# A decoder block with mixture of experts on eight cores: cross-attention, out-projection and last stage in another order, expert blocks of 128 and 64 rows

## Chip, cores, metric

One Trainium2 chip, all eight cores. Each core runs the same program on half a sequence (2048 of the 16384 tokens); nothing is exchanged between cores. The time is that of the slowest core, in device microseconds. The engines are TensorE (PE), VectorE (DVE), ScalarE (ACT), GpSimd (POOL) and SyncE (SP, which only issues DMAs here); POOL issues the DMAs that cast or gather.

## What is computed

One decoder block with two sublayers, cut to what matters here:

```python
# token mixing: three branches, gated, one out-projection, LayerNorm
p = softmax(q @ k.T * 128 ** -0.5)          # 4 heads, 256 memory rows
y_xa = p @ v
y_pool = pooled(u, windows 2, 4, 8, 16) @ w_pool_grp * pool_scale
merged = g0 * (y_pool @ w_br_pool) + g1 * (y_ret @ w_br_ret) + g2 * (y_xa @ w_br_xa)
x = layer_norm(ALPHA * x + merged @ w_out)
# channel mixing: best group of 4, then 2 of its 8 experts per token
act = silu(t @ w_gate[e]) * (t @ w_up[e])   # 1024 -> 256
out = sum over both experts of weight * (act @ w_down[e])   # 256 -> 1024
x = layer_norm(ALPHA * x + out)
```

There are 32 experts. A core's 2048 tokens make 4096 assignments, 128 per expert on average; which expert a token goes to is known only on the chip.

## The kernel before, in words

A core works on 16 tiles of 128 tokens, stage after stage. Each engine has its own program, a loop over tiles written out by hand, and waits on semaphores with constant counts; what is late on one engine holds everything behind it there.

- **Up to about 447 us** (retention, first merge, memory keys and values): not touched.
- **Cross-attention with pooling, 447 to 592 us** (`pe_xa`, `act_xa`, `dve_xa`, `pool_pn`): per tile i the scores (PE), their maximum (DVE, L953), the exponential (ACT, L892), the reciprocal of its sum (DVE, L959), the normalisation `Pn` (POOL, L965), eight transposes and a copy `pT` (PE L826, DVE L971), the product with v (PE L835, ACT L921). In the same iterations runs the pooling branch: its projection (PE L852), a copy (ACT L906), window sums and the mean (DVE L982, L991), the group map (PE L862). `P`, `Pn` and `pT` have one buffer each, so the exponential of tile i waits for the normalisation of tile i-1. On DVE the pooling of tile i stands ahead of the reciprocal of tile i.
- **Second merge, 592 to 757 us**: dense matmuls, not touched. POOL issues 32 casts of expert weights from float32 to a bfloat16 copy `wb` in HBM there; 96 such casts are spread over the program.
- **Out-projection, 757 to 905 us** (`pe_out`, `act_out`, `dve_out`, `pool_out`): per tile 16 matmuls, residual sum (DVE L1189), statistics by `bn_stats`, root (ACT L1173), a small product `nmr` (DVE L1204), normalise (ACT L1175), times `lnw` (DVE L1184), plus `lnb` (POOL L1217), a bfloat16 part `hib` (ACT L1169), the rest `lob` (POOL L1213), both transposed, copied (both by ACT, L1159 and L1161) and multiplied by the router.
- **Routing lists, 905 to 957 us** (`dve_sort`): which rows go to which block, as index tables `ixt`, `iyt` and, for overflow blocks, the expert's rows in `idw`.
- **Experts, 957 to 1376 us** (`pe_moe` and its like): 63 units of 128 rows. Unit `s` is an expert's first 128 rows, its weights (1.5 MB) loaded by SP. Unit `d` is an overflow block; there are 31 of them, for the rows from an expert's 129th on, and its weights are gathered by POOL through `idw`. An index past the end moves nothing, so an unused overflow block costs its instructions and not its bytes. Per unit: a gather of 128 rows of `x1d` (POOL L1413, issued six units ahead), eight transposes (PE L1451), copy (DVE L1521), gate and up matmuls (PE L1461), SiLU and product (ACT L1502, DVE L1531), two transposes (PE L1469), down matmuls (PE L1480), two copies, a scatter of rows to `yd` (POOL L1420). Gathers, scatters and weight gathers share one software DMA queue (q0).
- **Last stage, 1376 us to the end** (`dve_final`, `act_final`, `pool_final`): per tile two loads, two weighted sums (DVE L1596, L1598), mean, square and root (ACT), a small product (DVE L1611), normalise (ACT L1586), times `lnw` (DVE L1606), plus `lnb` (POOL L1616), store.

## Time and profile before

| | us |
|---|---|
| median of 3 runs (1495.77 to 1509.78) | 1498.97 |
| the profiled execution | 1500.48 |
| its span, slowest core (2) | 1498.9 |
| spans of the other cores | 1477.1 to 1490.6 |

| engine | busy us | share |
|---|---|---|
| PE | 1011.1 | 67% |
| DVE | 690.7 | 46% |
| ACT | 481.9 | 32% |
| POOL | 488.0 | 33% |

The span is what the profile shows from the first to the last instruction of the slowest core; the execution's own time lies 1.6 us above it. A share over the whole span says little here, since the stages have different limits; each is read by itself. PEclk is the granted clock of TensorE, 1.00 being 2.4 GHz and 0.50 being 1.2 GHz. Packets of q0 and of SP's queue q1 took 57.3% and 19.1% of the time of the 16 DMA engines.

### The profile page before, as it was taken

How to read it: one execution, taken by the hardware profiler on the slowest of the kernel's cores; microseconds unless marked ns; L12 is line 12 of the kernel's file. 1: busy time of each engine (PE TensorE's matmuls, PEld its weight loads, DVE VectorE, ACT ScalarE, POOL GpSimd, SP SyncE). 2: the span in 40 equal slices, each digit the busy share in tenths (PEclk: the TensorE clock that was granted, in tenths of full speed). 3: DMA queues.
4: the chain of work that ended last, by engine and by line, in shares of the span. 5: the costliest groups of instructions: out<-in, count | busy, mean ns of one | idle time of the engine just before them, and what ended most of it. 6: DMA issues, size and time to landing. Idle time of an engine off the chain costs nothing.

```text
span 1498.9 us, 19389 instructions; the slowest of 8 cores (1477.1 to 1498.9 us)
## 1 busy us (share of the span) xinstructions
PE 1011.1 (67%) x5880; PEld 515.7 (34%) x5990; DVE 690.7 (46%) x1262; ACT 481.9 (32%) x922; POOL 488.0 (33%) x469
## 2 busy tenths in 40 slices
PE   4889999989997765999976662354554566675000
PEld 2444555544443332444433342222222233332000
DVE  4636777741214554444446665621221222323786
ACT  3624544541125443222224542021111122222442
POOL 1025666650002321110025451232333334442233
PEclk9999999999999976999998885587887888888555
DMA  9793699999999533899994212399999988995663
GB/s 142 124 139 53 99 116 112 110 112 142 142 121 131 90 63 75 115 111 112 118 212 149 85 57 85 82 277 261 273 280 264 285 234 227 235 257 186 237 244 120
DMA packets 62405, 235.12 MB, mean 157 GB/s; under 512 B 14880, under 2 KB 19616, under 8 KB 53216
## 3 DMA queue, kind: packets, MB, share of 16 engines
q0 software_dynamic: 42448, 142.48, 57.3%
q1 hardware_dynamic: 19856, 91.38, 19.1%
q8 instruction: 52, 0.85, 0.2%
q14 instruction: 49, 0.40, 0.1%
HBM read 308.89 MB, written 95.94 MB: 270 GB/s over the span
## 4 chain that ended last, share of the span: by engine, by line
PE 35%; DMA 20%; DVE 15%; ACT 9%; issue 9%; POOL 9%; DVEq 1%; another core or an unknown queue 0%; POOLq 0%; ACTq 0%; SPq 0%
DMA A<-x1d,ixt 18%; PE pb L1034 7%; PE pb L499 6%; PE pb L1461 4%; PE pb L1039 4%; PE pb L726 3%; PE pb L731 3%; POOL ACC L1217 2%; POOL M L701 2%; POOL ACC L965 2%; DVE ACC L982 2%; DVE small L1204 2%; ACT ACC L892 1%; DVE ACC L1598 1%; DVE ACC L1596 1%
## 5 line engine op out<-in xcount | busy, mean ns | idle before, releaser
L499 PE MATMUL pb<-RING,A 128*128 128x512 bf16 x744 | 169.0, 379 | 5.4 <-ACT lnw L427 1.7
L1451 PE MATMUL pb<-identb,A 128*128 128x128 bf16 x504 | 45.8, 244 | 150.9 <-DMA A<-x1d,ixt 150.8
L1641 POOL DMA_DIRECT2D wb<-w_exp x96 | 51.7, 540 | 239.8 <-DVE M L1070 143.4
L1521 DVE COPY A<-pb 128x1024 bf16<-128x1024 bf16 x63 | 43.2, 685 | 146.3 <-PE pb L1451 141.6
L499 PEld LDWEIGHTS pb<-RING,A 128*128 128x128 bf16 x768 | 73.6, 98 | 90.2 <-issue 9.4
L1531 DVE TENSOR_TENSOR A<-pb,A 128x256 bf16<-128x256 f32 x63 | 26.7, 425 | 156.9 <-ACT A L1502 151.1
L1451 PEld LDWEIGHTS pb<-identb,A 128*128 128x128 bf16 x504 | 37.1, 109 | 172.6 <-issue 165.5
L1461 PE MATMUL pb<-RING,A 128*128 128x512 bf16 x319 | 92.6, 436 | 5.4 <-issue 3.6
L1064 DVE TENSOR_TENSOR ACC<-pb,ACC 128x512 bf16<-128x512 f32 x64 | 44.3, 692 | 100.5 <-PE pb L1039 88.8
L1413 POOL DMA_INDIRECT A<-x1d,ixt x63 | 64.3, 1021 | 65.1 <-issue 64.2
L1050 ACT ACTIVATE ACC<-pb 128x512 f32<-128x512 f32 x64 | 38.2, 597 | 124.3 <-PE pb L1034 124.3
L1513 ACT COPY A<-pb 128x256 bf16<-128x256 bf16 x63 | 23.5, 373 | 167.1 <-PE pb L1469 164.2
L1420 POOL DMA_INDIRECT yd<-M,iyt x43 | 43.5, 1011 | 95.3 <-DVE M L1537 74.0
L691 POOL TENSOR_SCALAR lnb<-lnw 128x256 bf16<-128x256 f32 x64 | 59.8, 934 | 28.8 <-ACT lnw L427 19.7
L965 POOL TENSOR_TENSOR ACC<-ACC,small 128x1024 bf16<-128x1024 f32 x16 | 30.3, 1893 | 112.9 <-DVE small L959 112.9
L1039 PE MATMUL pb<-ACC,RING 128*128 128x512 bf16 x252 | 65.2, 379 | 0.2
L1502 ACT ACTIVATE A<-pb 128x256 f32<-128x256 f32 x63 | 24.2, 384 | 124.6 <-PE pb L1461 106.7
L1616 POOL TENSOR_TENSOR M<-M,lnb 128x1024 f32<-128x1024 f32 x16 | 37.4, 2339 | 79.4 <-DVE M L1606 79.4
L726 PE MATMUL pb<-A,ACC 128*128 128x512 bf16 x251 | 61.3, 385 | 2.0 <-ACT ACC L581 1.4
L1034 PE MATMUL pb<-A,RING 128*128 128x512 bf16 x249 | 61.1, 385 | 1.6 <-ACT ACC L921 1.2
L752 DVE TENSOR_TENSOR M<-pb,UN 128x512 bf16<-128x512 f32 x32 | 22.0, 691 | 85.1 <-PE pb L731 84.6
L1034 PE MATMUL pb<-A,ACC 128*128 128x512 bf16 x252 | 60.1, 379 | 0.2
(267 smaller groups left out, 2242.1 us busy)
## 6 DMA issues: line engine op xcount, KB each, us to landing
wb<-w_exp POOLq DMA_DIRECT2D x96, 512.0 KB, 17.2
RING<-wb SPq DMA_DIRECT2D x32, 1536.0 KB, 20.8
A<-yd SPq DMA_DIRECT2D x32, 512.0 KB, 4.4
RING<-w_early POOLq DMA_DIRECT2D x15, 1024.0 KB, 36.8
A<-x_own SPq DMA_DIRECT2D x16, 512.0 KB, 3.8
y_out<-M SPq DMA_DIRECT2D x16, 512.0 KB, 2.7
ACC<-w_early POOLq DMA_DIRECT2D x6, 1024.0 KB, 27.3
A<-x_ownT POOLq DMA_DIRECT2D x4, 1024.0 KB, 26.7
```

Of the source, the lines that this page charges most:

```text
L499: ins = e.matmul(PB[pr][:, hf * 512:(hf + 1) * 512], lhsT=xT[:, k, t * 128:(t + 1) * 128], rhs=wv[:, k, :], start=(k == 0), stop=(k == 7))
L691: ins = e.tensor_scalar(out=S_bf[t % 2][:, h, :], in0=S[:, h, :], scalar1=GAMC[h], scalar2=None, op0=ALU.mult)
L726: ins = e.matmul(bank(b), lhsT=w8(gn)[:, k, jc], rhs=xT[:, k, cols], start=(k == 0), stop=(k == 7))
L731: ins = e.matmul(bank(4 + b), lhsT=w8(bn)[:, k, jc], rhs=Z[:, k, cols], start=(k == 0), stop=(k == 7))
L965: e.tensor_tensor(out=h4(Pn), in0=P, in1=rs[i % 2].unsqueeze(2).broadcast_to([128, 4, 256]), op=ALU.mult).then_inc(s_pn, 1)
L1034: ins = e.matmul(bank(b), lhsT=w8(gn)[:, k, jc], rhs=xT[:, k, cols], start=(k == 0), stop=(k == 7))
L1039: ins = e.matmul(bank(4 + b), lhsT=w4(("wbp", "wbx")[br])[:, k, j * 128:(j + 1) * 128], rhs=(YP, YX)[br][:, k, cols], start=(k == 0), stop ...
L1064: e.tensor_tensor(out=tm[n % 4], in0=bank(4 + n % 4), in1=sig[n % 4], op=ALU.mult).then_inc(s_mm, 1)
L1413: e.indirect_dma_start(out=XG[u % NXG], out_offset=None, in_=x1d, in_offset=bass.IndirectOffsetOnAxis(ap=ixt[:, c:c + 1], axis=0), bounds_ ...
L1451: ins = e.transpose(out=tp6[:, k, :], in_=XG[u % NXG][:, k * 128:(k + 1) * 128], identity=identb[:])
L1461: ins = e.matmul(bank(u % 2), lhsT=XGT[u % 2][:, k, :], rhs=w[:, k * 512:(k + 1) * 512], start=(k == 0), stop=(k == 7))
L1641: e.dma_start(out=wb[rows, cols], in_=w_exp[rows, cols]).then_inc(s_wc[ei // 8], 16)
```

## The change

1. **Cross-attention.** `P`, `Pn` and `pT` get a second buffer (in `UN`), so a wait on them now means the tile two back. The transposes and the product with v of a tile come one iteration later (19 iterations instead of 18). On DVE the pooling of the tile before stands between maximum and reciprocal. The 16 halo columns of the pooling projection are computed for all four groups at once ahead of the loop (`pe_uh`, `act_uh`).
2. **Out-projection.** The mean comes from the accumulator of the residual sum, the variance from a Square with accumulator on ACT; `bn_stats` and `bn_aggr` go. `nmr` becomes an operation with one input tile. The addition of `lnb` moves from POOL to DVE, the copy `x1Tlo` from ACT to DVE. POOL keeps `lob`.
3. **Experts.** 192 fixed rows: an `s` unit of 128 for each expert and an `x` unit of 64 more. The `x` rows of two neighbouring experts share one gathered and transposed block of 128; both units multiply the whole block and keep their half of the rows, with the weights that the `s` unit has already brought. Overflow blocks begin at the 193rd row; there are 30. So there are 94 units in 78 blocks, in the order s, s, x, x, d, d for each pair of experts. Fixed weights have four places, overflow weights two. POOL clears `UN` once.
4. **Routing lists** for 78 columns instead of 63, with a third term.
5. **Last stage.** Normalisation, `lnw` and `lnb` are two operations with a tensor and a scalar on DVE; ACT's Identity, the small product and POOL's addition go.

```diff
+FIX = 192
+NDYN = 30
+NCOL = NEXP + NDYN + NEXP // 2
 BIGIDX = 16384
 GAMC = [float((1.0 - 2.0 ** (-5.0 - h)) ** C) for h in range(H)]
...
+        units, blocks = [], []
+        for q in range(NEXP // 2):
+            for ei in (2 * q, 2 * q + 1):
+                blocks.append(("s", ei))
+                units.append(("s", ei, len(blocks) - 1))
+            blocks.append(("x", q))
+            units += [("x", 2 * q, len(blocks) - 1), ("x", 2 * q + 1, len(blocks) - 1)]
+            for j in (2 * q, 2 * q + 1):
+                if j < NDYN:
+                    blocks.append(("d", j))
+                    units.append(("d", j, len(blocks) - 1))
+        NU, NB = len(units), len(blocks)
...
+        s_place = [RING[:, 6144:12288], RING[:, 18432:24576], RING[:, 12288:18432], RING[:, 0:6144]]
+        d_place = [Mb[:, 8192:14336], UN[:].bitcast(BF16)]
...
-        P = h4(acc_f32(XA0, 1024))
-        Pn = acc_bf16(XA0 + 4096, 1024)
-        pT = acc_bf16(XA0 + 6144, 1024).rearrange("p (q s) -> p q s", q=8)
+        P = [h4(acc_f32(XA0, 1024)), h4(UN[:, 0:1024])]
+        Pn = [acc_bf16(XA0 + 4096, 1024), UN[:, 2048:2560].bitcast(BF16)]
+        pT = [acc_bf16(XA0 + 6144, 1024).rearrange("p (q s) -> p q s", q=8), UN[:, 2560:3072].bitcast(BF16).rearrange("p (q s) -> p q s", q=8)]
...
-            for i in range(18):
+            pe_uh(e)
+            for i in range(19):
                 if i < 16:
                     pe_sc(e, i)
-                    if i + 4 < 16:
-                        pe_xq(e, i + 4)
+                if 2 <= i <= 17:
+                    pe_grp(e, i - 2)
+                if i + 4 < 16:
+                    pe_xq(e, i + 4)
+                if i < 16:
                     pe_pool(e, i)
-                if 1 <= i <= 16:
-                    pe_pt(e, i - 1)
-                if i >= 2:
-                    pe_pv(e, i - 2)
-                if 1 <= i <= 16:
-                    pe_grp(e, i - 1)
+                if 2 <= i <= 17:
+                    pe_pt(e, i - 2)
+                if i >= 3:
+                    pe_pv(e, i - 3)
...
-            if i > 0:
-                e.wait_ge(s_pn, i)
+            if i >= 2:
+                e.wait_ge(s_pn, i - 1)
...
+            for i in range(19):
...
                     act_exp(e, i)
                     if i + 4 < 16:
                         act_xq(e, i + 4)
+                if 2 <= i <= 17:
+                    act_yp(e, i - 2)
+                if i >= 3:
+                    act_yx(e, i - 3)
                 if 1 <= i <= 16:
                     act_tail(e, i - 1)
                 if i < 16:
                     act_pool(e, i)
-                if 1 <= i <= 16:
-                    act_yp(e, i - 1)
-                if i >= 2:
-                    act_yx(e, i - 2)
...
-            if i > 0:
-                e.wait_ge(s_pt, i)
-            e.tensor_tensor(out=h4(Pn), in0=P, in1=rs[i % 2].unsqueeze(2).broadcast_to([128, 4, 256]), op=ALU.mult).then_inc(s_pn, 1)
+            if i >= 2:
+                e.wait_ge(s_pt, i - 1)
+            e.tensor_tensor(out=h4(Pn[i % 2]), in0=P[i % 2], in1=rs[i % 2].unsqueeze(2).broadcast_to([128, 4, 256]), op=ALU.mult).then_inc(s_pn, 1)
...
                     dve_max(e, i)
                 if 1 <= i <= 16:
-                    dve_pT(e, i - 1)
+                    dve_pool(e, i - 1)
                 if i < 16:
-                    dve_pool(e, i)
                     dve_rs(e, i)
+                if i >= 2:
+                    dve_pT(e, i - 2)
...
-                    e.wait_ge(s_tpl, t + 1)
-                    e.copy(out=x1Tlo[:], in_=tpl).then_inc(s_xlo, 1)
+                if s < NT:
+                    sm, nmean, ss, s1, r1, nmr = ln_small(s)
+                    e.wait_ge(s_nmean, s + 1)
+                    e.activation(out=sqo, in_=xo[s % 4], func=AF.Square, bias=nmean, accum_out=ss).then_inc(s_sq, 1)
+                    e.wait_ge(s_sq, s + 1)
+                    e.activation(out=s1, in_=ss, func=AF.Sqrt, scale=1.0 / D, bias=epsT[:, 0:1]).then_inc(s_s1, 1)
+                    e.wait_ge(s_nmr, s + 1)
+                    e.activation(out=xo[s % 4], in_=xo[s % 4], func=AF.Identity, scale=r1, bias=nmr).then_inc(s_nrm, 1)
...
+                t = s - 3
+                if 0 <= t < NT:
+                    e.wait_ge(s_tpl, t + 1)
+                    if t > 0:
+                        e.wait_ge(s_rt, t)
+                    e.tensor_copy(out=x1Tlo[:], in_=tpl).then_inc(s_xlo, 1)
+                if s < NT:
...
+                    e.scalar_tensor_tensor(out=xo[s % 4], in0=xo[s % 4], scalar=ALPHA, in1=PB[s % 2][:], op0=ALU.mult, op1=ALU.add,
+                                           accum_out=sm).then_inc(s_res, 1)
+                    e.wait_ge(s_res, s + 1)
+                    e.tensor_scalar(out=nmean, in0=sm, scalar1=-1.0 / D, scalar2=None, op0=ALU.mult).then_inc(s_nmean, 1)
...
+                if 0 <= t < NT:
                     e.tensor_tensor(out=xo[t % 4], in0=xo[t % 4], in1=lnw[:], op=ALU.mult).then_inc(s_lw, 1)
...
-                    for c in range(2):
-                        ins = e.bn_stats(out=st6[:, c, :], in_=xo[s % 4][:, c * 512:(c + 1) * 512])
-                    ins.then_inc(s_st6, 1)
-                    e.wait_ge(s_st6, s + 1)
-                    e.bn_aggr(out=mv1, in_=st6.rearrange("p c s -> p (c s)")).then_inc(s_mv1, 1)
...
-                    e.scalar_tensor_tensor(out=nmr, in0=mv1[:, 0:1], scalar=-1.0, in1=r1, op0=ALU.mult, op1=ALU.mult).then_inc(s_nmr, 1)
...
+                    e.tensor_scalar(out=nmr, in0=nmean, scalar1=r1, scalar2=None, op0=ALU.mult).then_inc(s_nmr, 1)
                 if 0 <= t < NT:
                     e.wait_ge(s_lw, t + 1)
                     e.tensor_tensor(out=ACC[:, t, :], in0=xo[t % 4], in1=lnb[:], op=ALU.add).then_inc(s_x1, 1)
+
+        def pool_out(e):
+            for t in range(NT):
+                e.wait_ge(s_hib, t + 1)
+                if t >= 2:
+                    e.wait_ge(s_tpl, t - 1)
+                e.tensor_tensor(out=lob[t % 2], in0=ACC[:, t, :], in1=hib[t % 4], op=ALU.subtract).then_inc(s_lob, 1)
...
+            e.scalar_tensor_tensor(out=ga, in0=rk3, scalar=128.0, in1=row3(xadd, 32), op0=ALU.is_ge, op1=ALU.mult)
+            e.tensor_tensor(out=gb, in0=rk3, in1=row3(e128, 32), op=ALU.add)
+            e.scalar_tensor_tensor(out=POS, in0=rk3, scalar=float(FIX), in1=row3(Dv, 32), op0=ALU.is_ge, op1=ALU.mult).then_inc(s_sort, 1)
+            e.wait_ge(s_sort, step())
+            e.tensor_tensor(out=ga, in0=ga, in1=gb, op=ALU.add).then_inc(s_sort, 1)
+            e.wait_ge(s_sort, step())
...
+        def pool_dyn(e, j):
+
+            if j >= NDYN:
                 return
-            if u >= PERIOD:
-                e.wait_ge(s_dn, u - PERIOD + 1)
-            j = units[u][1]
-            e.indirect_dma_start(out=exp_place[u % PERIOD], out_offset=None, in_=wb, in_offset=bass.IndirectOffsetOnAxis(ap=idw[:, j:j + 1], axis=0),
...
+        def sp_expert(e, ei):
+
             if ei % 8 == 0:
                 e.wait_ge(s_wc[ei // 8], 16 * 25)
-            if u >= PERIOD:
-                e.wait_ge(s_dn, u - PERIOD + 1)
-            e.dma_start(out=exp_place[u % PERIOD], in_=wb[ei * 128:(ei + 1) * 128, :]).then_inc(s_we[u % PERIOD], 16)
...
+            w, b = weights_of(u), units[u][2]
+            e.wait_ge(s_xgt, b + 1)
+            if units[u][0] != "x":
+                e.wait_ge(*landed_unit(u))
...
+                e.activation(out=sqf, in_=ACC[:, t, :], func=AF.Square, bias=nmean, accum_out=ss).then_inc(s_fact, 1)
+                e.wait_ge(s_fact, 2 * t + 1)
                 e.activation(out=sd, in_=ss, func=AF.Sqrt, scale=1.0 / D, bias=epsA).then_inc(s_fact, 1)
...
+                if i > 0:
+                    t = i - 1
                     o = ob[t % 4]
-                    e.wait_ge(s_fact, 3 * t + 3)
-                    e.tensor_tensor(out=o, in0=o, in1=lnw[:], op=ALU.mult).then_inc(s_fw, 1)
-                if i < NT:
-                    e.wait_ge(s_fact, 3 * i + 2)
-                    e.reciprocal(out=r_, in_=sd).then_inc(s_fd, 1)
-                    e.wait_ge(s_fd, 3 * i + 2)
-                    e.tensor_tensor(out=nm_, in0=nmean, in1=r_, op=ALU.mult).then_inc(s_fd, 1)
-
-        def pool_final(e):
-            for t in range(NT):
-                e.wait_ge(s_fw, t + 1)
-                e.tensor_tensor(out=ob[t % 4], in0=ob[t % 4], in1=lnb[:], op=ALU.add).then_inc(s_fb, 1)
+                    sm, nmean, ss, sd, r_ = f_sm(t)
+                    e.wait_ge(s_fd, t + 1)
+                    if t >= 4:
+                        e.wait_ge(s_st[t % 4], 64 + 16 * (t // 4))
+                    e.scalar_tensor_tensor(out=o, in0=ACC[:, t, :], scalar=nmean, in1=lnw[:], op0=ALU.add, op1=ALU.mult).then_inc(s_fw, 1)
+                    e.wait_ge(s_fact, 2 * t + 2)
+                    e.reciprocal(out=r_, in_=sd).then_inc(s_fw, 1)
+                    e.wait_ge(s_fw, 2 * t + 2)
+                    e.scalar_tensor_tensor(out=o, in0=o, scalar=r_, in1=lnb[:], op0=ALU.mult, op1=ALU.add).then_inc(s_fb, 1)
...
+            for b in range(3, 6):
+                pool_gather(e, b)
+
+            e.memset(UN[:], 0.0).then_inc(s_mk, 1)
+            e.wait_ge(s_mk, 3)
+            pool_dyn(e, 0)
+            pool_dyn(e, 1)
+            for b in range(NB + 1):
+                if b > 0 and blocks[b - 1][0] == "d":
+                    pool_dyn(e, blocks[b - 1][1] + 2)
+                if b + 6 < NB:
+                    pool_gather(e, b + 6)
+                if b > 0:
+                    pool_scatter(e, b - 1)
 
         def sp_prog(e):
```

DVE in cross-attention, one tile of the third pooling group (`pb1` the scores, `pb2` the transposes), before:

```order
L953 TENSOR_REDUCE small<-pb1 128x4
L971 COPY ACC<-pb2 128x1024
L982 TENSOR_TENSOR ACC<-ACC 128x527
L982 TENSOR_TENSOR ACC<-ACC 128x526
L991 SCALAR_TENSOR_TENSOR ACC<-ACC 128x512
L959 RECIPROCAL small<-small 128x4
```

and now:

```order
L983 TENSOR_REDUCE small<-pb1 128x4
L1012 TENSOR_TENSOR ACC<-ACC 128x527
L1012 TENSOR_TENSOR ACC<-ACC 128x526
L1021 SCALAR_TENSOR_TENSOR ACC<-ACC 128x512
L989 RECIPROCAL small<-small 128x4
L1001 COPY UN<-pb2 128x1024
```

The copy has moved behind the reciprocal and belongs to the tile two back; the pooling rows belong to the tile before.

DVE in the out-projection, one tile (`pb0`, `pb1` the projection, `pb2` the transposes, `pb3` the router), before:

```order
L1184 TENSOR_TENSOR A<-A,lnw 128x1024
L1189 SCALAR_TENSOR_TENSOR A<-A,pb1 128x1024
L1192 BN_STATS small<-A 128x6 x2
L1195 BN_AGGR small<-small 128x2
L1199 TENSOR_TENSOR gates<-pb3,br32 128x36
L1202 RECIPROCAL small<-small 128x1
L1204 SCALAR_TENSOR_TENSOR small<-small 128x1
```

and now:

```order
L1215 COPY x1Tlo<-pb2 128x1024
L1220 SCALAR_TENSOR_TENSOR A,small<-A,pb1 128x1024
L1223 TENSOR_SCALAR small<-small 128x1
L1229 TENSOR_TENSOR A<-A,lnw 128x1024
L1232 TENSOR_TENSOR gates<-pb3,br32 128x36
L1235 RECIPROCAL small<-small 128x1
L1237 TENSOR_SCALAR small<-small 128x1
L1240 TENSOR_TENSOR ACC<-A,lnb 128x1024
```

The copy and the addition are new on DVE; the statistics are gone from it.

PE in the expert stage (`pb0` gate and up, `pb1` and `pb2` down, `pb3` the transposes), two units before:

```order
L1461 MATMUL pb0<-RING,A 128x512 x8
L1480 MATMUL pb1<-M,A 128x512 x4
L1451 MATMUL pb3<-identb,A 128x128 x8
L1469 MATMUL pb3<-identb,A 128x128 x2
L1461 MATMUL pb0<-UN,A 128x512 x8
```

and now, the two `s` units of a pair and the first `x` unit:

```order
L1499 MATMUL pb0<-RING,A 128x512 x8
L1518 MATMUL pb2<-UN,A 128x512 x4
L1488 MATMUL pb3<-identb,A 128x128 x8
L1507 MATMUL pb3<-identb,A 128x128 x2
L1499 MATMUL pb0<-RING,A 128x512 x8
L1518 MATMUL pb1<-RING,A 128x512 x4
L1507 MATMUL pb3<-identb,A 128x128 x2
L1499 MATMUL pb0<-RING,A 128x512 x8
```

A unit keeps its 14 matmuls; the eight transposes of rows stand once for each block, so a pair of experts has them five times in six units.

## Rows read from the trace of the kernel before

**Rows 1.** Busy time by stage: us, PE, PEld, DVE, ACT, POOL busy, PEclk, DMA share, GB/s
```profile
447.00:592.00 145.00, 92.33 (x584) 49.72 (x592) 71.73 (x112) 66.55 (x206) 38.08 (x31) 0.84 0.59 87
...
757.00:905.00 148.00, 91.28 (x790) 53.02 (x801) 94.02 (x128) 65.35 (x77) 67.96 (x32) 0.86 0.41 123
...
957.00:1225.00 268.00, 140.21 (x749) 70.22 (x764) 61.32 (x113) 46.39 (x103) 90.60 (x90) 0.78 0.93 261
1225.00:1376.00 151.00, 106.18 (x612) 52.64 (x622) 47.41 (x86) 38.79 (x88) 68.08 (x68) 0.90 0.84 228
1376.00:1499.00 123.00, 0.00 (x0) 0.00 (x0) 87.87 (x112) 45.70 (x65) 38.24 (x17) 0.50 0.58 205
```

**Rows 2.** Groups by line in cross-attention: busy us, mean ns, idle before, releaser
```profile
L965 POOL TENSOR_TENSOR ACC<-ACC,small 128x1024 bf16<-128x1024 f32 x16 | 30.3, 1893 | 112.9 <-DVE small L959 112.9
...
L982 DVE TENSOR_TENSOR ACC<-ACC 128x527 f32<-128x527 f32 (+3 forms) x40 | 28.2, 706 | 22.5 <-ACT ACC L906 19.9
...
L953 DVE TENSOR_REDUCE small<-pb 128x4 f32<-128x1024 f32 x16 | 19.2, 1203 | 15.0 <-PE pb L816 14.6 <-issue 0.3
...
L971 DVE COPY ACC<-pb 128x1024 bf16<-128x1024 bf16 x16 | 11.1, 692 | 41.6 <-PE pb L835 39.7 <-PE pb L826 1.9
```

**Rows 3.** Timeline of POOL in cross-attention: start, us, what, idle before
```profile
457.13 1.89 POOL L965 TENSOR_TENSOR ACC<-ACC,small 128x1024 bf16<-128x1024 f32 x1 [21.59 <-DVE small L959]
...
584.07 1.89 POOL L965 TENSOR_TENSOR ACC<-ACC,small 128x1024 bf16<-128x1024 f32 x1 [6.74 <-DVE small L959]
```

**Rows 4.** Timeline of PE in one cross-attention tile
```profile
525.04 1.89 PE L804 MATMUL pb<-A,RING 128*128 128x512 bf16 x8
```

**Rows 5.** Timeline of the out-projection stage, one tile period
```profile
838.74 2.12 POOL L1213 TENSOR_TENSOR A<-ACC,A 128x1024 bf16<-128x1024 f32 x1 [1.50 <-ACT A L1169]
...
839.10 1.77 DVE L1204 SCALAR_TENSOR_TENSOR small<-small 128x1 f32<-128x1 f32 x1
...
842.31 1.23 DVE L1184 TENSOR_TENSOR A<-A,lnw 128x1024 f32<-128x1024 f32 x1 [1.44 <-ACT A L1175]
...
847.90 1.78 DVE L1204 SCALAR_TENSOR_TENSOR small<-small 128x1 f32<-128x1 f32 x1
```

**Rows 6.** Software DMA queue, 957 to 1225 us: packets, MB, share of engines
```profile
q0 software_dynamic: 10151, 45.45, 62.7%
```

**Rows 7.** The same queue, 1225 to 1376 us
```profile
q0 software_dynamic: 8278, 14.61, 41.7%
```

**Rows 8.** Waits, 957 to 1225 us: total, times, longest
```profile
PE pb L1451 <- DMA A<-x1d,ixt: 124.1, 21, 13.4
```

**Rows 9.** Waits, 1225 to 1376 us
```profile
PE pb L1451 <- DMA A<-x1d,ixt: 26.7, 7, 8.8
```

**Rows 10.** Timeline of PE in the expert stage
```profile
1265.63 1.01 PE L1451 MATMUL pb<-identb,A 128*128 128x128 bf16 x8 [8.15 <-DMA A<-x1d,ixt]
...
1365.09 1.89 PE L1461 MATMUL pb<-RING,A 128*128 128x512 bf16 x8
...
1368.70 1.89 PE L1461 MATMUL pb<-M,A 128*128 128x512 bf16 x8
```

**Rows 11.** Timeline of POOL in the expert stage
```profile
1242.29 1.01 POOL L1413 DMA_INDIRECT A<-x1d,ixt  x1 [0.30 <-issue]
```

**Rows 12.** Timeline of the last stage, two tiles and the last one
```profile
1427.31 1.27 DVE L1596 SCALAR_TENSOR_TENSOR ACC<-A,wk,ACC 128x1024 f32<-128x1024 f32 x1
...
1432.38 1.53 DVE L1611 TENSOR_TENSOR small<-small 128x1 f32<-128x1 f32 x1
1433.83 1.27 DVE L1596 SCALAR_TENSOR_TENSOR ACC<-A,wk,ACC 128x1024 f32<-128x1024 f32 x1
...
1487.71 2.34 POOL L1616 TENSOR_TENSOR M<-M,lnb 128x1024 f32<-128x1024 f32 x1 [1.30 <-DVE M L1606]
1487.86 3.26 DVE L1606 TENSOR_TENSOR M<-M,lnw 128x1024 f32<-128x1024 f32 x1 [0.30 <-ACT M L1586]
```

**Rows 13.** Groups by line while the routing lists are built
```profile
L1350 DVE TENSOR_SCALAR A<-iota_b,UN,cmisc 128x63 bf16<-128x63 bf16 x32 | 9.4, 294 | 0.0
```

272 lines of the change are left out of this document (119 added, 153 removed).

## The prediction, made before the changed kernel was run

> **What bounds the kernel now.** I read the table of stages first: 447 to 592 us cross-attention, 757 to 905 out-projection, 957 to 1376 experts, then the last stage [rows 1]. Two things are to be seen there. No stage that the change touches keeps an engine busy throughout, so each hangs on a chain or a transfer. And the expert stage has two halves: up to 1225 us the DMA engines are at 0.93 and move 261 GB/s, after it 0.84 and 228 GB/s.
>
> In the groups by line of cross-attention POOL's normalisation is idle for 112.9 us, always for the reciprocal [rows 2]: the tiles go round one loop over three engines. Its first and last starts, 457.13 and 584.07, give 8.46 us a tile [rows 3]. In the out-projection the small DVE product that a 1-column operand should make short takes 1.77 us, and ends as POOL's 2.12 us subtraction ends; tiles come every 8.80 us (839.10 to 847.90) [rows 5].
>
> In the expert stage TensorE waits 124.1 us for gathered rows before 1225 us and 26.7 us after [rows 8, 9]. The software queue carries 45.45 MB before and 14.61 MB after [rows 6, 7]. The difference is overflow weights. I evaluated the reference's routing on its own inputs: core 2 has 17 experts with more than 128 rows, the other cores 14 to 17, and no expert on any core has over 170. 17 blocks of 1.57 MB are 26.7 MB, and the remaining 18.7 MB fit the rows moved. So the first 17 overflow blocks load weights, and those that follow from 1225 us on are empty.
>
> **The change, part by part.**
>
> *Cross-attention.* With two buffers the loop of three engines opens, and the fullest engine sets the pace. TensorE: 92.33 us over 16 tiles is 5.8 us [rows 1], with four projections that stand ahead of the loop and part of it at a lower clock (0.84 on average); one projection of eight matmuls at full clock takes 1.89 us as shown, 1.73 from start to start [rows 4]. I take 5.5 us. DVE: maximum 1.20, copy 0.69, the mean over 512 float32 columns, taken at 0.7 as well, and one to four window sums of 0.71 [rows 2]; with gaps 3.7 us in the first pooling group, 6.2 in the fourth. There TensorE has no projection left, so DVE sets those four tiles. 11 x 5.5 + 4 x 6.2 = 85 us against 127: minus 42. The halo matmuls were in the loop and now stand ahead of it: plus 2. **Minus 40.** Bounds: nothing shortens below TensorE's 5.3 (minus 43); if the waits that remain cost 1.2 us a tile, minus 22. The transposes and the product come an iteration later, which costs one more short iteration at the end. POOL issues twelve casts and three weight loads in this stage; its DMA share of 0.59 in 145 us is 86 us [rows 1], still less than the 105 left, and what would not be done runs on beside the second merge.
>
> *Out-projection.* On DVE come the copy (0.69) and the addition, on the model of the multiply 1.23 [rows 2, 5]; the statistics go. Copy, residual, multiply, addition are 0.7 + 3 x 1.23 = 4.4 us; five small operations and eight gaps add 1.4, which makes 5.8. The one-input `nmr` no longer stands behind POOL. But two operations with two inputs in SBUF are left beside POOL's 2.12 us. What happens then is seen in the last stage: DVE's multiply by `lnw` starts at 1487.86, beside POOL's addition (1487.71, 2.34 us), and takes 3.26 us instead of 1.23 [rows 5, 12]. `lob` starts one cast (about 1.1 us) after the addition ends, so it covers the copy and the residual and the next multiply waits some 0.7 us: 6.5. TensorE has 91.28 / 16 = 5.7 us [rows 1] and must wait for the copy, now on DVE, before the router's product and the next projection: another 0.3, 6.8 us. 16 x (8.8 - 6.8): **minus 32.** Bounds: 5.8 a tile (minus 48), 7.8 (minus 16).
> The Trainium skill, SBUF — State Buffer, "SBUF: two separate sides", speaks against this move: DVE and GpSimd share a port pair as an exclusive lock, a GpSimd operation against a DVE one with two SBUF inputs, and whichever starts first keeps it for the whole instruction. By it a tile takes 6.5 us or more, without it 5.8; the row at 1487.86 agrees with the page.
>
> *Routing lists.* 64 comparisons grow from 63 to 78 columns; the wider one takes 294 ns now [rows 13]. With in proportion at most 24% more that is up to 4 us, at least 1; the third term is two passes over 512 columns and a small one, 1.5. **Plus 4.**
>
> *Experts.* All overflow loads vanish, 17 on core 2. Fixed loads, gathered rows and scattered rows stay. TensorE gets 94 units for 63. Undisturbed, a unit takes 3.61 us: 1365.09 to 1368.70 [rows 10]. That pair of starts has no row transposes in it and still takes as long as those with them, since the product of gate and up has to come back through ACT and DVE; so I take nothing off for the shared blocks. 94 x 3.61 = 339 us, and 15 us for the first gather and the last unit (1368.70 to 1376 is 7.3, the start taken alike): 354. Hidden beside it: POOL's issues, five gathers, five scatters and two weight gathers per pair of experts at 1.02 + 0.30 us [rows 11] = 15.8 us in 21.7 us; the clearing of `UN`, behind six gathers. If the cover went, POOL's queue would hold the gathers and TensorE would wait for rows.
> To that come stalls. The gather issued at 1242.29 was used at 1265.63, after 23 us [rows 10, 11]; it was wanted 11 us earlier at most. Now a gather is issued six blocks ahead, which in units is 7.2 instead of 6: from issue to use some 5.6 units, 20 us, against 4 units, 14 us. And no weights stand ahead of it in its queue. The rows after 1225 us lost 26.7 us in 27 blocks [rows 9]; I take a quarter of that rate, 0.23 us for each of 78 blocks: 18. Together 372 against 419: **minus 47.** Bounds: 354 (minus 65), and the full rate, 432 (plus 13).
>
> *Last stage.* A tile takes 6.52 us (1427.31 to 1433.83), with 1.53 us for the small product behind POOL [rows 12]. Now: four operations of 1.28 and two small ones, 5.65 us with gaps, and POOL idle: 16 x 0.87 = 14. At the end the blocked multiply, POOL's 2.34 and ACT's normalisation go, two DVE operations stay: 5. **Minus 19** (bounds 14 and 24).
>
> Sum: -40 - 32 + 4 - 47 - 19 = -134. The profiled execution took 1500.5 us: 1366. The median of the runs is 1.5 us lower: **1365 us**.
>
> **The rivals.**
> 1. *Everything at its better bound* (experts 354, out-projection 5.8 a tile, cross-attention 5.3): 1365 - 18 - 16 - 3 = 1328. For it: the longer lead of gathers; against: 23 us of latency seen without any overflow weights in flight. Chance 0.15.
> 2. *Rows decide the expert stage.* 261 GB/s over 268 us and 228 over 151 are 104.4 MB [rows 1]; without 26.7 there remain 77.7; at 228 GB/s they take 341 us, just what TensorE needs, and two chains at their limit disturb each other. With 1.0 us lost per block: 432, in all 1425. For it: the second half as it stands; against: each unit there moves 1.3 MB, now 0.8. Chance 0.2.
> 3. *Slower: a unit keeps today's pace of the quiet half.* 27 units in 151 us are 5.6 us. If that is a cost per unit (queue latency, a clock at 1.2 GHz after each wait: the transposes at 1265.63 took 1.01 us) and not per byte, 94 units take 526 + 15 = 541 us, 169 more than forecast: 1534. It decides from 5.2 us a unit on ((372 + 134 - 15) / 94). Against: 3.61 in the row above, in a stretch with all gathers landed. Chance 0.04.
> 4. *The tile stages give half*: a wait comes in place of the one removed, most likely DVE in its fixed order. 1365 + 36 = 1401. Chance 0.08.
> That the change doesn't do what it says, with overflow still loaded, is shut out by the counts above, which don't depend on the chip.
>
> **The numbers.** 0.53 for 1365. The range reaches halfway into rivals 1 and 2: 1328 to 1425. Within 1% of 1499 (about what a measurement can tell from no change) is 1484 to 1514; between rival 3 and the rest 0.02 falls there. Faster 0.94, slower 0.04.
>
> **What would show it.** Normalisation starts 5.5 us apart, 6.2 in the last four tiles; else the loop is still closed. `nmr` at 0.2 us, and the multiply by `lnw` in the out-projection above 1.3 us; if POOL is the one that waits instead, `lob` takes over 2.2. In the experts no 12288-byte rows in the software queue, granted clock above 0.95, units 3.6 us apart; a wait for gathered rows over 40 us in all would mean rival 2. The last stage under 105 us. I am wrong if the expert stage takes over 400 us.

## The result

The changed kernel takes 1418.05 us in the median of four runs (1415.01 to 1443.42), the kernel before 1502.7 (four runs, 1495.77 to 1509.78). The ratio is 0.943, 95% interval 0.9365 to 0.9495: faster by 85 us. In the run of 1443.42 us cores 4 and 5 were granted a clock of 0.87 instead of 0.91, and the ratio leaves it out. The forecast was 1365 us with a range of 1328 to 1425. The profiled execution took 1419.68 us; its slowest core is 3. Cores and clocks:

```profile
core 0: 1383.6 us, clock 0.918
...
core 3: 1418.1 us, clock 0.903
core 4: 1396.1 us, clock 0.906
```

By stages (from the first instruction of a stage to that of the next), slowest core against slowest core, 2 before and 3 after:

| stage | before, core 2 | after, core 3 | difference | forecast | after, all cores |
|---|---|---|---|---|---|
| cross-attention | 143.7 | 96.7 | -47 | -40 | 96.6 to 96.7 |
| out-projection and lists | 196.2 | 169.4 | -27 | -28 | 163.8 to 173.3 |
| experts | 420.7 | 436.9 | +16 | -47 | 405.5 to 438.4 |
| last stage | 120.8 | 98.4 | -22 | -19 | 97.6 to 100.1 |

What the second merge and the start differ by is 1 us. So three stages came out within a microsecond of the forecast or better, and the whole miss lies in the experts. The +16 compares slowest with slowest: before, the expert stage took 402 to 421 us over the cores, and cores 4 to 7 alone went from 405.5 to 413.4 us to 405.5 to 409.0, so for them it is a draw. Stretches of core 3 after, with the columns of [rows 1], in the order of the table:

```profile
446.00:542.00 96.00, 80.33 (x560) 46.45 (x560) 74.02 (x112) 67.49 (x206) 38.04 (x31) 0.93 1.00 121
713.00:830.00 117.00, 86.76 (x792) 48.22 (x792) 83.05 (x140) 73.59 (x94) 31.13 (x16) 0.91 0.53 153
883.00:1319.00 436.00, 344.78 (x1940) 163.11 (x1940) 150.64 (x275) 126.41 (x284) 191.19 (x187) 0.91 0.71 187
1319.00:1418.00 99.00, 0.00 (x0) 0.00 (x0) 84.43 (x112) 25.90 (x49) 0.00 (x0) 0.50 0.76 255
```

**Cross-attention.** POOL's timeline, which answers to [rows 3]: normalisations alternate between `ACC` and `UN`. They start 5.05 us apart on average up to 507.31, while projections remain, and 6.00 in the four tiles after it.

```profile
451.78 1.89 POOL L995 TENSOR_TENSOR ACC<-ACC,small 128x1024 bf16<-128x1024 f32 x1 [18.56 <-DVE small L989]
...
507.31 1.89 POOL L995 TENSOR_TENSOR UN<-UN,small 128x1024 bf16<-128x1024 f32 x1 [2.83 <-DVE small L989]
...
525.27 1.89 POOL L995 TENSOR_TENSOR ACC<-ACC,small 128x1024 bf16<-128x1024 f32 x1 [3.64 <-DVE small L989]
531.31 1.89 POOL L995 TENSOR_TENSOR UN<-UN,small 128x1024 bf16<-128x1024 f32 x1 [3.64 <-DVE small L989]
```

Two stretches of the loop show which engine is full: TensorE (second column) between 470 and 490 us, in the second pooling group; VectorE (fourth) nearly, between 490 and 512.8 us, in the third, with TensorE no longer busy throughout.

```profile
470.00:490.00 20.00, 20.00 (x152) 11.79 (x150) 16.69 (x26) 17.00 (x54) 9.63 (x8) 1.00 1.01 150
490.00:512.80 22.80, 20.25 (x156) 11.76 (x153) 20.17 (x31) 17.94 (x56) 9.86 (x9) 1.00 1.01 122
```

**Out-projection.** Groups by line (busy, mean ns, idle before). The small product (L1237) takes 0.214 us instead of [rows 5]'s 1.77; the multiply by `lnw` (L1229) 1.81 instead of 1.23.

```profile
L1229 DVE TENSOR_TENSOR A<-A,lnw 128x1024 f32<-128x1024 f32 x16 | 29.0, 1810 | 0.1
L1240 DVE TENSOR_TENSOR ACC<-A,lnb 128x1024 f32<-128x1024 f32 x16 | 21.4, 1337 | 0.0
L1237 DVE TENSOR_SCALAR small<-small 128x1 f32<-128x1 f32 x16 | 3.4, 214 | 1.7
L1247 POOL TENSOR_TENSOR A<-ACC,A 128x1024 bf16<-128x1024 f32 x16 | 34.1, 2129 | 87.7 <-ACT A L1206 87.7
```

**Experts, core 3.** A unit is counted from one SiLU (ACT L1541) to the next. Undisturbed it takes 3.61 us, as [rows 10] said. But once in six units it takes over 7. ScalarE's timeline there shows the gap, and nothing visible ends it ("remote"):

```profile
1115.47 0.37 ACT L1553 COPY A<-pb 128x256 bf16<-128x256 bf16 x1 [0.89 <-PE pb L1507]
1120.70 0.38 ACT L1541 ACTIVATE A<-pb 128x256 f32<-128x256 f32 x1 [4.85 <-remote]
```

TensorE's timeline of the same moment. Its twelve matmuls are on record as issued by 1117.5, in step; but in the packed trace the semaphore of the eight came at 1120.56, and that of the four after them at 1121.35, 0.79 us later, about what four matmuls take. Had only the message been late, the two would have come together; so I read that the array itself stood still. A start in this view is then no proof of work.

```profile
1114.71 1.89 PE L1499 MATMUL pb<-RING,A 128*128 128x512 bf16 x8
1116.43 1.03 PE L1518 MATMUL pb<-RING,A 128*128 128x512 bf16 x4
1121.93 0.27 PE L1507 MATMUL pb<-identb,A 128*128 128x128 bf16 x1 [4.47 <-DVE A L1573]
```

I call this a hold. It costs twice: behind it TensorE's clock is down at 1.2 GHz (0.50 in the second row), and the next unit takes 5.0 us instead of 3.6.

```profile
1118.00:1120.00 2.00, 0.00 (x0) 0.00 (x0) 0.00 (x0) 0.00 (x0) 1.46 (x2) 1.00 0.87 269
1122.00:1124.00 2.00, 2.00 (x7) 0.76 (x8) 0.28 (x1) 0.44 (x2) 0.94 (x1) 0.50 0.01 4
```

In POOL's timeline just ahead of it stand the two gathers of overflow weights (L1468), 3.84 us apart:

```profile
1111.01 1.02 POOL L1468 DMA_INDIRECT M<-wb,idw  x1 [1.59 <-PE pb L1488]
1112.30 1.00 POOL L1452 DMA_INDIRECT A<-x1d,ixt  x1 [0.27 <-issue]
1113.57 1.01 POOL L1459 DMA_INDIRECT yd<-M,iyt  x1 [0.27 <-issue]
1114.85 1.02 POOL L1468 DMA_INDIRECT UN<-wb,idw  x1 [0.27 <-issue]
```

**Experts, core 4.** No holds; here TensorE waits for gathered rows. The gather issued at 956.29 is used at 984.39, 28 us later, with the DMA engines at 0.93. POOL, PE, the waits of 960 to 1300 us, and two stretches:

```profile
956.29 1.03 POOL L1452 DMA_INDIRECT A<-x1d,ixt  x1 [0.30 <-issue]
984.39 1.01 PE L1488 MATMUL pb<-identb,A 128*128 128x128 bf16 x8 [5.30 <-DMA A<-x1d,ixt]
```

```profile
PE pb L1488 <- DMA A<-x1d,ixt: 34.7, 11, 5.9
```

```profile
950.00:1050.00 100.00, 85.15 (x493) 41.59 (x494) 37.23 (x67) 31.32 (x71) 47.78 (x48) 0.93 0.93 213
...
1150.00:1250.00 100.00, 80.49 (x466) 39.02 (x464) 35.38 (x64) 29.96 (x68) 47.48 (x47) 0.93 1.00 218
```

The software queue q0 and SP's queue q1 on this core, 960 to 1240 us: packets, MB, share of the engines. Rows (q0) take over half of the engines' time for 25.91 MB, weights (q1) 37.9% for 34.58 MB.

```profile
q0 software_dynamic: 15238, 25.91, 56.9%
q1 hardware_dynamic: 3163, 34.58, 37.9%
```

All cores side by side: **loss** is the time between successive SiLU starts less 3.61 us, summed over the intervals (the first of the 93 left out), and sorted by the unit at which an interval ends (six units are two fixed experts s1 and s2, two of 64 rows x1 and x2, two overflow units d1 and d2). The last column sums, where a SiLU starts over 1 us behind the start of its unit's last gate matmul, what that is over the usual 0.53 us; 1.5 us of it is the very first SiLU, on every core.

| core | loss | at s2 | at x1 | at x2 | at d1 | holds: sum of SiLU delays |
|---|---|---|---|---|---|---|
| 0 | 53.5 | 31.6 | 7.2 | 9.3 | 4.6 | 38.5 |
| 1 | 83.9 | 57.7 | 21.2 | 2.6 | 1.7 | 59.8 |
| 2 | 65.0 | 39.1 | 11.4 | 8.3 | 5.6 | 49.4 |
| 3 | 81.6 | 57.9 | 18.4 | 1.6 | 2.9 | 62.2 |
| 4 | 51.3 | 0.8 | -1.6 | 1.8 | 43.1 | 1.5 |
| 5 | 50.7 | 1.5 | -1.5 | 6.2 | 43.9 | 1.5 |
| 6 | 50.9 | 1.3 | -1.6 | 18.5 | 31.9 | 1.4 |
| 7 | 53.4 | 7.0 | -1.5 | 8.4 | 35.4 | 1.5 |

The four cores of one die are held, the four of the other wait for rows. The kernel before had such delays too, shorter ones: 22.8 us on core 3, 13 to 19 on cores 0 to 2, 1.5 or less on cores 4 to 7. It also tells something on their cause. Leaving out the first SiLU and taking the last weight gather issued before each, 27 of the delays over 1 us stand behind the 61 empty gathers of its cores 0 to 3 and 8 behind the 63 full ones, 1.0 to 3.7 us and 1.1 to 2.2 us long.

### The profile page after: what moved, and what is told of

It is laid out like the page before. It is cut to its first block, busy times and chain, and to the rows that moved or that the text cites. A ratio compares the mean times of both kernels' runs of the same rounds, so it can differ in the third digit from the quotient of the medians.

```text
span 1418.1 us, 21400 instructions; the slowest of 8 cores (1383.6 to 1418.1 us)
## 1 busy us (share of the span) xinstructions
PE 1102.5 (78%) x6544; PEld 551.2 (39%) x6544; DVE 728.0 (51%) x1358; ACT 511.5 (36%) x1016; POOL 444.8 (31%) x467
## 4 chain that ended last, share of the span: by engine, by line
PE 58%; DVE 13%; issue 12%; ACT 7%; POOL 4%; another core or an unknown queue 3%; DMA 3%; DVEq 0%; ACTq 0%; SPq 0%; POOLq 0%
PE pb L1499 12%; PE pb L1065 8%; PE pb L520 7%; PE pb L1518 4%; PE pb L1070 4%; PE pb L747 4%; PE pb L752 4%; PE pb L1507 2%; PE pb L1488 2%; PE pb L1169 2%; POOL M L722 2%; PE pb L826 1%; DVE ACC L1637 1%; DVE ACC L1635 1%
## 5 line engine op out<-in xcount | busy, mean ns | idle before, releaser
L520 PE MATMUL pb<-RING,A 128*128 128x512 bf16 x768 | 172.9, 379 | 3.9 <-ACT lnw L448 1.5
L1573 DVE TENSOR_TENSOR A<-pb,A 128x256 bf16<-128x256 f32 (+1 forms) x94 | 39.8, 424 | 261.5 <-ACT A L1541 216.7
L1499 PE MATMUL pb<-RING,A 128*128 128x512 bf16 x512 | 141.4, 426 | 2.6 <-issue 0.2
L520 PEld LDWEIGHTS pb<-RING,A 128*128 128x128 bf16 x768 | 73.6, 98 | 90.2 <-issue 9.3
L1541 ACT ACTIVATE A<-pb 128x256 f32<-128x256 f32 (+1 forms) x94 | 35.9, 382 | 193.8 <-PE pb L1499 125.2
L1452 POOL DMA_INDIRECT A<-x1d,ixt x78 | 79.6, 1021 | 68.1 <-issue 67.4
L1459 POOL DMA_INDIRECT yd<-M,iyt x52 | 52.5, 1009 | 128.5 <-DVE M L1580 116.5
L1518 PE MATMUL pb<-RING,A 128*128 128x512 bf16 x256 | 69.8, 398 | 14.5 <-ACT A L1553 9.5
L1499 PEld LDWEIGHTS pb<-RING,A 128*128 128x128 bf16 x512 | 50.1, 106 | 68.9 <-issue 30.8
L1507 PE MATMUL pb<-identb,A 128*128 128x128 bf16 x188 | 26.9, 227 | 63.4 <-DVE A L1573 53.1
L1065 PE MATMUL pb<-A,RING 128*128 128x512 bf16 x256 | 62.2, 387 | 1.2 <-ACT ACC L950 1.2
L1247 POOL TENSOR_TENSOR A<-ACC,A 128x1024 bf16<-128x1024 f32 x16 | 34.1, 2129 | 87.7 <-ACT A L1206 87.7
L752 PE MATMUL pb<-ACC 128*128 128x512 bf16 x256 | 60.5, 379 | 0.0
L1562 DVE COPY A<-pb 128x1024 bf16<-128x1024 bf16 x78 | 53.2, 681 | 11.4 <-remote 8.0
```

The source lines that it names most:

```text
L520: ins = e.matmul(PB[pr][:, hf * 512:(hf + 1) * 512], lhsT=xT[:, k, t * 128:(t + 1) * 128], rhs=wv[:, k, :], start=(k == 0), stop=(k == 7))
L752: ins = e.matmul(bank(4 + b), lhsT=w8(bn)[:, k, jc], rhs=Z[:, k, cols], start=(k == 0), stop=(k == 7))
L1065: ins = e.matmul(bank(b), lhsT=w8(gn)[:, k, jc], rhs=xT[:, k, cols], start=(k == 0), stop=(k == 7))
L1452: e.indirect_dma_start(out=XG[b % NXG], out_offset=None, in_=x1d, in_offset=bass.IndirectOffsetOnAxis(ap=ixt[:, c:c + 1], axis=0), bounds_ ...
L1459: e.indirect_dma_start(out=yd, out_offset=bass.IndirectOffsetOnAxis(ap=iyt[:, c:c + 1], axis=0), in_=yb[b % NYB], in_offset=None, bounds_c ...
L1499: ins = e.matmul(bank(u % 2), lhsT=XGT[b % 2][:, k, :], rhs=w[:, k * 512:(k + 1) * 512], start=(k == 0), stop=(k == 7))
```

## Experiments on the expert stage

Two theories stood against each other. G: the gathers of overflow weights cause the holds. All 30 are empty here, every index past the end. L: the loads of fixed weights, 1.57 MB each, of which two land in that moment.

**1. Without the weight gathers.**

```diff
         def pool_dyn(e, j):
-            if j >= NDYN:
...
+            return
...
-            if units[u][0] != "x":
+            if units[u][0] == "d":
+                e.wait_ge(s_mk, 3)
+            elif units[u][0] == "s":
                 e.wait_ge(*landed_unit(u))
```

> The changed kernel without the 30 gathers of overflow weights (the overflow units still run, on whatever the weight buffers hold; this data has no overflow row, so all their rows are thrown away). Theory G: the gathers, whose 128 rows all lie out of bounds here, hold up the queue and PE once in six units; then the stalls of 4 to 5 us at the second fixed expert of a pair go, core 3's expert stage falls from 421 us to about 355, and the run to about 1355 us. Theory L: the two loads of fixed weights that run at that moment are to blame; then the stage stays at 405 to 438 us and the run at 1405 to 1420. If only cores 0 to 3 gain, the stall there is the gathers' and what cores 4 to 7 lose is something else.

The run took 1395.27 us. The holds are gone on all cores but for one of 2 us on core 3 (3.6 us for 62.2). But its stage fell from 437 to 401 us and not to 355: with the holds away cores 0 to 3 wait for rows as the others do. All eight cores lose 42 to 56 us, stages 398 to 412. The waits for rows, core 1:

```profile
PE pb L1485 <- DMA A<-x1d,ixt: 47.3, 16, 8.9
```

So G is right on the holds and wrong on what is left: a second bound lies just beneath.

**2. The gathers two units later.**

```diff
-                if b > 0 and blocks[b - 1][0] == "d":
-                    pool_dyn(e, blocks[b - 1][1] + 2)
+                kb, ib = blocks[b - 1] if b > 0 else ("", 0)
+                if kb == "s" and ib % 2 == 1 and ib > 1:
+                    pool_dyn(e, ib - 1)
+                if kb == "x" and ib > 0:
+                    pool_dyn(e, 2 * ib + 1)
```

> The same 30 gathers of overflow weights, each issued about two units later (while the two 64-row units run). Theory G: the stall moves with them, from the second fixed expert of a pair to the 64-row units, and the sum of the stalls is the same (stage 405 to 438 us). Theory L: the stall stays at the second fixed expert and the stage is unchanged.

The run with the profile took 1447.52 us. On core 3 nothing is lost at s2 any more (0.8 us) and 40.6 at x2, 13 times: the holds moved by two units, with the gathers, as theory G has it. Their sum did not stay the same, against its second half: 40.6 us at x2 for 57.9 at s2. POOL's issue and ScalarE's gap behind it:

```profile
1076.66 1.02 POOL L1468 DMA_INDIRECT M<-wb,idw  x1 [0.27 <-issue]
1084.48 0.38 ACT L1541 ACTIVATE A<-pb 64x256 f32<-64x256 f32 x1 [4.25 <-remote]
```

The other die now lost 99 to 111 us, nearly all at the second overflow unit, waiting for its weights. Core 5, its waits, and one such gather with its use:

```profile
PE pb L1499 <- DMA UN<-wb,idw: 73.6, 12, 7.9
...
1085.38 1.01 POOL L1468 DMA_INDIRECT UN<-wb,idw  x1 [0.27 <-issue]
1095.90 3.50 PE L1499 MATMUL pb<-UN,A 128*128 128x512 bf16 x8 [5.52 <-DMA UN<-wb,idw]
```

An empty gather still has to pass through the queue. There it took 10.2 us from issue to landing in the median of the 30, and 10.5 us to its use here, so issued two units later it comes too late.

**3. Without the fixed loads, and 4. with them later.**

```diff
-            return s_we[i % 4], 16 * (i // 4 + 1)
+            return s_we[i % 4], 16
...
-            e.dma_start(out=s_place[ei % 4], in_=wb[ei * 128:(ei + 1) * 128, :]).then_inc(s_we[ei % 4], 16)
+            if ei < 4:
+                e.dma_start(out=s_place[ei % 4], in_=wb[ei * 128:(ei + 1) * 128, :]).then_inc(s_we[ei % 4], 16)
```

> The changed kernel with only the first four loads of fixed weights; the other 28 are left out, so that experts 4 to 31 are computed with the weights of experts 0 to 3. 44 MB less move in the expert stage. Theory L: row gathers land at once and PE is not held: no stall above 1 us, a stage of about 355 us on all cores, run about 1350. Theory G: the stalls of cores 0 to 3 stay, 60 us on core 3. If both stay, the bound is neither (stage over 400 us).

```diff
-                e.wait_ge(s_dn, unit_no["x", ei - 4] + 1)
+                e.wait_ge(s_dn, unit_no["x", ei - 4] + 4)
```

> The loads of fixed weights issued three units later, so that they run beside the first units of the next six. Theory L: the stall of 4 to 5 us moves by three units (cores 0 to 3: from the second fixed expert to the first overflow unit or the one after), and its sum is about the same, within 20 us of 405 to 438. Theory G: the stall stays where it was.

Without loads (1417.62 us) the two dies part. Cores 4 to 7 lose 0.2 us in all, and their stage takes 354.7 to 357.0 us: the 354 of the forecast without its stalls. Cores 1 and 3 keep their 13 holds (58.0 and 62.7 us), 433 and 438 us; on cores 0 and 2 the sum falls to 27 and 32 us. Spans:

```profile
core 2: 1377.3 us, clock 0.919
core 3: 1415.3 us, clock 0.905
core 4: 1333.7 us, clock 0.925
```

The rows' own packets are only a seventh faster for it: 54.5% of the engines' time for 28.96 MB, where it was 56.9% for 25.91. The software queue on core 4, 960 to 1240 us, as above:

```profile
q0 software_dynamic: 16936, 28.96, 54.5%
```

With the loads three units later (1420.32 us) the holds stayed at s2 (57.4 and 60.3 us on cores 1 and 3), and cores 4 to 7 lost 53 to 57 us, now at d1 and d2 alike. So the loads don't cause the holds, and the waits for rows vanish with the loads but not by shifting them.

**5. Loads in thirds, and 6. one third per unit.**

```diff
-            return s_we[i % 4], 16 * (i // 4 + 1)
+            return s_we[i % 4], 48 * (i // 4 + 1)
...
+        def sp_piece(e, ei, p):
+            cols = slice(p * 2048, (p + 1) * 2048)
+            e.dma_start(out=s_place[ei % 4][:, cols], in_=wb[ei * 128:(ei + 1) * 128, cols]).then_inc(s_we[ei % 4], 16)
...
-            e.dma_start(out=s_place[ei % 4], in_=wb[ei * 128:(ei + 1) * 128, :]).then_inc(s_we[ei % 4], 16)
+            for p in range(3):
+                sp_piece(e, ei, p)
```

> Each load of fixed weights goes as three DMAs of a third of the columns, issued together, so its packets are 4096 bytes like those of the software queue and not 12288. Theory P (an engine takes turns between queues by packet, and the large packets take three quarters of it): row gathers land sooner, the 51 to 53 us that cores 4 to 7 lose over 3.61 us a unit fall to 30 or less, their stage from 406 us to about 385. Theory B (the bytes of two loads in a row fill the engines, whatever their packets): no change beyond 5 us. Either way cores 1 and 3 keep their 13 stalls at the second fixed expert.

```diff
-            for ei in range(4, NEXP):
-                sp_expert(e, ei)
+            for m in range(2, NEXP // 2):
+                for p in range(3):
+                    for ei in (2 * m, 2 * m + 1):
...
+                        e.wait_ge(s_dn, unit_no["x", ei - 4] + 1 + 2 * p)
+                        sp_piece(e, ei, p)
```

> The same thirds, but one of them per unit instead of all six of a pair in two units: same bytes, no burst. Theory B (burst): the row gathers no longer wait behind a load; cores 4 to 7 lose under 20 us over 3.61 us a unit instead of 51, stage about 370. If it is the sum of the bytes that is too much for the stretch (theory S), they still lose 50 us, spread over the units. Cores 1 and 3 keep the stalls of the weight gathers (about 60 us) in both.

These two and all later experiments but 9 ran on another chip, on which the held die is the other one, cores 4 to 7. What the change itself loses there is seen in experiment 12, whose expert stage is that of the changed kernel: 51.5 to 55.6 us on cores 0 to 3. In thirds (1424.86 us in the profiled run) these cores lost 58 to 60 us: no better, some 5 us worse; theory P falls. Spread (1465.65 us, with 0.85 to 0.87 of the clock granted on cores 0 to 3) they lost 54 to 60 us: the burst is not it either, B falls and S is left, by exclusion. Core 0 of the run in thirds, 960 to 1240 us:

```profile
q0 software_dynamic: 15247, 25.35, 56.1%
q1 hardware_dynamic: 9310, 33.89, 40.2%
```

These are the shares of the changed kernel, though every packet of both queues now has at most 4096 bytes. In that queue q1 a packet of 4096 bytes took 216 ns on average, in q0 394. So it isn't the size of a packet that makes rows dear: a byte of a row costs about twice a byte of a weight at either size.

**7. One gather in six units instead of two.**

```diff
-            if j >= NDYN:
+            if j >= NDYN or j % 2 == 1:
                 return
...
-            if units[u][0] != "x":
+            if units[u][0] == "d" and units[u][1] % 2 == 1:
+                e.wait_ge(s_mk, 3)
+            elif units[u][0] != "x":
                 e.wait_ge(*landed_unit(u))
```

> The changed kernel with only every second gather of overflow weights (the odd overflow units run on whatever their buffer holds; none has a row that counts here). Theory 1, the hold is a price per gather: the two cores of a die that lose 62 us to it lose about 30. Theory 2, it is the second gather on the heels of the first: they lose under 10 us, as without any gather. The cores that wait for rows instead (50 us) don't change in either.

1408.41 us. The holds of the two worst cores fell from 65 and 63 us (experiment 12, with both gathers, same chip) to 47.5 and 46.9 us, 14 of them at s2, most some 3.2 us long. On cores 4 and 6 they fell from 41 and 37 to 28 and 20 us. Neither theory hit: it is no fixed price per gather, since half of them leave three quarters of it on the worst cores, nor is it the second alone.

**8. Rows in bfloat16.** The experts' output rows in half the bytes.

```diff
-    yd = nc.dram_tensor("yd", [2 * T, D], F32, kind="Internal").ap()
+    yd = nc.dram_tensor("yd", [2 * T, D], BF16, kind="Internal").ap()
...
-        yb = [m_f32(i * 4096, 1024) for i in range(4)] + [Ab[:, 12288 + i * 2048:12288 + (i + 1) * 2048].bitcast(F32) for i in range(2)]
+        yb = [m_bf16(i * 4096, 1024) for i in range(4)] + [Ab[:, 12288 + i * 2048:13312 + i * 2048] for i in range(2)]
...
-        YL = [Ab[:, i * 2048:(i + 1) * 2048].bitcast(F32) for i in range(6)]
+        YL = [Ab[:, i * 2048:i * 2048 + 1024] for i in range(6)]
```

> The changed kernel with the experts' output rows kept in bfloat16, so a scattered row and a row that the last stage loads have half the bytes. Theory D (the cores without the hold are bound by DMA time, of which rows take 0.55): the scatters are half of those packets; if a half-size packet takes half the time, 0.14 of 405 us comes free, the 51 us fall below 20 and those cores' stage to 375 us. If a packet costs about the same whatever its size, under 10 us. The two cores with the hold stay near 437 us, and so the run near 1410.

1418.67 us in the profiled run; the five runs lie between 1414.15 and 1488.57 us, and no ratio to the kernel before is on record. The cores that wait for rows lost 25 to 30 us instead of 50 to 60, their stage took 379 to 384 us: half of the waits gone with the 8.4 MB that the scatters lost, somewhat less than D said. The held cores 5 and 7 stayed at 435, and they set the time. Spans:

```profile
core 3: 1356.1 us, clock 0.918
...
core 6: 1374.7 us, clock 0.916
core 7: 1417.1 us, clock 0.903
```

**9. Both mended.** Experiment 8 with the edit of experiment 1.

> The changed kernel with rows in bfloat16 and without the gathers of overflow weights (the overflow units run, none has a row that counts here), so without the hold and with less DMA time for rows: what the rebuilt expert stage is worth if both losses are mended. If the two causes add up as read, every core does its expert stage in 354 + 25 = 375 to 385 us, the run takes about 1358 and beats new tiles with old experts and bfloat16 rows (1372). If taking the gathers away only lets the rows wait longer, as it did with rows in float32 (401 to 412 us instead of 405), it ends at 1370 or more and the rebuilt experts are no gain even then.

1366.88 us, ratio 0.9126 (0.9103 to 0.9149). Stages of 373.5 to 382.7 us, losses of 18 to 29. The two causes add up in the stage. The median is 9 us above the expected figure, the profiled execution, with 1361.85 us, 4.

## Experiments on the tile stages

**10. New tile stages, old experts.** The lists, the 63 units and their weights as in the kernel before; all else as changed.

> Cross-attention, out-projection and last stage as changed, with the expert stage and the routing lists of the kernel before (128 fixed rows, 31 overflow units, 63 units). By the stages read so far the tile stages give 47 + 30 + 22 = 99 us, so about 1402 us against 1502: then the rebuilt expert stage gives nothing, or costs 10 to 20 us on the slowest core (1418 us). If the rebuilt experts do help and a tile stage was credited with it, this is at 1440 or more.

1397.33 us, ratio 0.9317 (0.9274 to 0.936). The intervals of the two ratios just miss each other (0.9365 to 0.9495 for the changed kernel, on the other chip): the rebuilt expert stage costs some 20 us instead of bringing 47. Stages: 96.7, 161.9 to 167.1 for out-projection and lists, experts 399 to 418, last stage 98 to 101. What the new lists cost is read by itself: from the first instruction of `dve_sort` to its last they take 46.5 us with 78 columns and 44.3 with 63, on every core of both runs, so 2.2 us.

**11. The same with rows in bfloat16** (the edit of experiment 8).

> New tile stages, expert stage of the kernel before, rows in bfloat16. Its DMA engines are at 0.90 to 0.98 for the first 300 us. Theory D: half of the scattered bytes, 8.4 MB of some 104, go: 408 to 418 us fall by about 30, the run from 1397 to about 1370, a version faster than both kernels. If packets cost the same whatever their size: 1390 or more.

1372.24 us, ratio 0.9152 (0.9112 to 0.9192). Expert stages of 379 to 396 us instead of 399 to 418, as theory D has it. **This version beats both kernels**, and it keeps the overflow blocks in full. Experiment 9, with rebuilt experts and no weight gathers at all, can't be told from it: the intervals overlap.

**12. A short `lob`.**

```diff
-                e.tensor_tensor(out=lob[t % 2], in0=ACC[:, t, :], in1=hib[t % 4], op=ALU.subtract).then_inc(s_lob, 1)
+                e.tensor_tensor(out=lob[t % 2][:, 0:64], in0=ACC[:, t, 0:64], in1=hib[t % 4][:, 0:64], op=ALU.subtract).then_inc(s_lob, 1)
```

> Out-projection only: GpSimd's subtraction for the low half computes 64 of its 1024 columns (the rest of that buffer keeps old values). If its 2.1 us beside VectorE's two-input operations is what makes the multiply by lnw take 1.81 us instead of 1.23, the multiply falls to about 1.23 and the tile from 6.65 us to 6.0, the stage by about 10 us. If TensorE's 5.7 us with the wait for the copy sets the tile, the multiply gets shorter but the tile stays at 6.5 or more.

1424.44 us. On core 3 the multiply by `lnw` fell to 1.23 us and the addition to 1.22:

```profile
L1229 DVE TENSOR_TENSOR A<-A,lnw 128x1024 f32<-128x1024 f32 x16 | 19.7, 1231 | 0.1
...
L1247 POOL TENSOR_TENSOR A<-ACC,A 128x64 bf16<-128x64 f32 x16 | 4.9, 305 | 110.1 <-ACT A L1206 110.1
```

The tile stayed: from one residual sum (L1220) to the next it is 6.77 us on average for 6.65, and over all cores 6.41 to 6.86 for 6.56 to 6.89. The second case of the expectation holds, with one correction: the copy that TensorE waits for is ScalarE's of the high half (L1190; on core 3, 730 to 825 us, 18.7 us in 8 waits, and 15.4 in 10 in the changed kernel), not the one that went to VectorE. In the changed kernel's own timeline of VectorE both sides are seen: beside POOL's subtraction (from 734.04) the multiply takes 3.14 us, and one tile on VectorE stands idle 2.74 us for TensorE anyway.

```profile
734.11 3.14 DVE L1229 TENSOR_TENSOR A<-A,lnw 128x1024 f32<-128x1024 f32 x1
737.56 1.22 DVE L1240 TENSOR_TENSOR ACC<-A,lnb 128x1024 f32<-128x1024 f32 x1
742.11 1.22 DVE L1220 SCALAR_TENSOR_TENSOR A<-A,pb 128x1024 f32<-128x1024 f32 x1 [2.74 <-PE pb L1169]
```

The Trainium skill, SBUF — State Buffer, "SBUF: two separate sides", has it that a GpSimd operation that reads SBUF and a VectorE one with two SBUF inputs exclude each other for the whole instruction. The row at 734.11 and its 1.23 us in experiment 12 agree.

## Why the prediction came out as it did

- **Cross-attention, -40 forecast, -47 measured.** The mechanism was right in the main: the loop opened, and the fullest engine sets the pace. But TensorE sets it only in the first two pooling groups (20.00 of 20 us busy between 470 and 490); from the third on it is VectorE (5.24 us a tile, 507.31 to 512.55, with TensorE waiting for L1021), not in the last four tiles alone. Tiles came at 5.05 and 6.00 us on average instead of 5.5 and 6.2; the term was too cautious, and even its better bound (-43) was passed.
- **Out-projection and lists, -28 forecast, -23 to -32 measured over the cores.** 6.56 to 6.89 us a tile over the cores for 6.8. The lock was foreseen and is there. But the step that let it set the pace, 5.8 without it and 6.5 with it, was wrong: without it the tile takes as long (experiment 12). So the size came out by luck in part, and the bound of 5.8 a tile (-48) was not reached with the lock away. The wait that is left stands in TensorE, for a copy of ScalarE that the sum had no term for. The lists cost 2.2 us and not 4.
- **Last stage, -19 forecast, -22 measured.** 5.62 us a tile (1356.21 to 1361.83 between L1635 starts) for 5.65 in the middle of the stage; the rest of the gain lies at its end.
- **Experts, -47 forecast, +16 measured: here the forecast failed.** The base was right within 3 us: 94 units at 3.61 and 15 us, 354, is what cores 4 to 7 take when the fixed loads are away (354.7 to 357.0). The step that failed is the term for stalls, 18 us, a quarter of a rate read from the quiet half of the kernel before [rows 9]. The quarter had no row behind it; 51 us over 78 blocks are 0.65 us a block and not 0.23. The stalls were 51 to 84 us, for two reasons:
  - *The step "no weights stand ahead of it in its queue".* What a gather shares with the fixed loads is not the queue but the 16 engines, and these were at 0.93 to 1.00. The latency did fall, but not far enough: in the median a gather took 17.6 us from issue to landing on core 4 (960 to 1240 us), against 22.0 on the same core of the kernel before (1225 to 1376 us) and 5.9 with the loads gone (experiment 3), and the lead was 20 us by the prediction's own count; the slower ones are waits, as the one of 28 us above. The engines moved 213 to 218 GB/s, where the kernel before moved 261 GB/s at 0.93 [rows 1]. A rate from a stretch that carries mostly weights doesn't hold for one with more rows in it: rows are 25.91 of 60.78 MB here, and were 18.7 of some 70 MB in that stretch. Experiments 3 and 8 show that the waits go with the bytes of weights and of rows; 5 and 6 speak against the size of the packets and the burst. This was rival 2, at two thirds of its size, and with a stage of 405 us instead of 432. It counted 77.7 MB; moved were 44.0 MB of weights and 37.2 of rows (core 4, 885 to 1300 us), 3.9 MB of rows more than before, as each of the 15 added blocks is gathered in full, empty rows too. The Trainium skill, DMA: Bandwidth & Descriptors, "Issuing engines are not separate DMA queues", says that DMAs started by ScalarE, SyncE or GpSimd run on the same 16 engines and interleave. Experiment 3 agrees, as SP's loads and POOL's gathers were in different queues.
  - *The step that an index past the end moves nothing.* Empty weight gathers were costed at nothing but POOL's issue. Each pair holds TensorE on one die, on its two worst cores for 3.2 to 5.3 us and on the others mostly for less, and slows the unit after it. That costs cores 1 and 3 another 30 us (82 to 84 against 51 to 53). No rival had this. The rows to see it in were in the kernel before: 22.8 us of delays on core 3.
- **"I am wrong if the expert stage takes over 400 us":** it took 405 to 438. The total stayed in its range only because the range reached to rival 2, and because the tile stages gave 10 us more; with the mechanism of the expert stage missed, that is luck. One price was also added up wrongly: half of what the three tile stages give (40, 32 and 19) is 45 us, not the 36 of rival 4.
- Of the signs named in the prediction, those of the tile stages came, and no 12288-byte row was left in the software queue; the clock above 0.95 did not, it was 0.91 in the stage. The sign for rival 2, waits for rows of over 40 us in all, came on three of the four cores 4 to 7 (37.0 to 44.7 us, 880 to 1300 us) and not on the slowest core, where it was 6.1 us.

**What stays open.** By what path a weight gather holds TensorE, why mostly an empty one, and why on one die only. The two chips that I saw had it on different dies. Open too is why a byte of a row takes twice the engines' time of a byte of a weight. A hint: between experiment 1 and the changed kernel the DMA engines move the same bytes, but the page counts 47.2 MB more read from HBM, 30 times 1.57 MB, as if every row past the end were read in full and dropped. In experiment 7, with 15 gathers, it counts 23.6 MB more. Changed kernel:

```profile
DMA packets 65630, 212.45 MB, mean 150 GB/s; under 512 B 19312, under 2 KB 24048, under 8 KB 58608
HBM read 311.25 MB, written 103.81 MB: 293 GB/s over the span
```

Experiment 1:

```profile
DMA packets 61309, 212.42 MB, mean 152 GB/s; under 512 B 14992, under 2 KB 19728, under 8 KB 54288
HBM read 264.06 MB, written 103.81 MB: 264 GB/s over the span
```

Whether that count is measured or worked out from the descriptors the page doesn't tell. By it the change saved no reading at all, as the kernel before read 308.89 MB.

## What to carry to other kernels

Cost an expert or gather stage by DMA engine time, not by bytes, and each queue by itself: take the share of the engines and the MB that its rows and its weights took in a stretch of the same kernel, since a byte of one can cost twice a byte of the other. If no such stretch exists, treat the rate as unknown from both sides. Don't cost a gather whose indices are all out of bounds at nothing; take it out once and look. When a change of several parts gains, run its parts alone: here the tile stages brought 103 us and the new expert stage took 20 of them back.

## What was not expected of the hardware

- With gathers of 12288-byte rows that are all out of bounds in flight, TensorE stood still for up to 5.3 us in the changed kernel with its matmuls issued and its weights landed, on all four cores of one die and none of the other.
- A packet of 4096 bytes in the software queue took 159 ns in the median and 390 on average on core 4 (960 to 1240 us, 6317 packets), one of 12288 bytes of the loads 462 and 602 (2814 packets). The long tail belongs to the row packets and not to full engines alone: with the loads gone and the engines at 0.57 the row packets still took 159 and 335 ns (experiment 3, same stretch).
- Taking a 2.1 us lock off the longest operation of VectorE left the tile as long as it was (6.65 with it and 6.77 us without it).
